# A two-layer decoder step: the norm before the feed-forward product rebuilt, layer 1's first norm begun inside the last product, sample rows in four column groups

### What is the reference?

```python
def rmsnorm(x, g):
    xf = x.astype(F32)
    y = xf * lax.rsqrt(jnp.mean(xf * xf, axis=-1, keepdims=True) + EPS) * g.astype(F32)
    return y.astype(x.dtype)

# in layer(x, i, ...):
    h = rmsnorm(x, norm_mix[i])
    ...                                  # projections, token mixer, memory attention
    x = x + jnp.concatenate([tok, mo], axis=-1) @ w_out[i]
    gu = rmsnorm(x, norm_ffn[i]) @ w_ffn_in[i]
    g, u = jnp.split(gu, 2, axis=-1)
    x = x + (jax.nn.silu(g) * u) @ w_ffn_out[i]      # D_MODEL 1024, D_FF 2816
```

### What does the change do?

The norm before the feed-forward product forms T1, T2 and T3 straight from the transposes in PSUM (gain and subtraction in one VectorE operation per 128 columns) instead of storing the gained rows first; VectorE takes over the last tile's low parts and that of T4 from GpSimd, and ScalarE scales the next tile before it makes the high parts. TensorE runs the first two up products among the last transposes. `sample_down` writes four column groups of 256 into one PSUM bank half instead of two of 512. The stored rows of the gated product are fetched ahead of the last row-sum store and weight load. Layer 1's first norm starts on ScalarE during layer 0's last down product, with VectorE scaling its rows; the last product's adds go bank by bank, and the output is stored in column halves.

```diff
+LAST = [2, 3, 0, 1]
...
+                def row_sum_and_load(c):
+                    store_row_sum(c - 1)
+                    sp.wait_ge(y_stored, 16 * ((NCH - 1) * L + c))
+                    down_load(c)
-                        store_row_sum(c - 1)
-                        sp.wait_ge(y_stored, 16 * ((NCH - 1) * L + c))
-                        down_load(c)
+                        if c < NCH - 1:
+                            row_sum_and_load(c)
...
                     x_load(1, 0, k) if k < 8 else None
+                    if k == 2:
+                        row_sum_and_load(NCH - 1)
...
-            for half in range(2):
-                sp.wait_ge(down_added, DOWN_ADDED[7] + DOWN_ADDED[7 if half else 5])
-                for i in range(4 * half, 4 * half + 4):
-                    sp.dma_start(y_prompt[0, i * P:(i + 1) * P, :], x[:, i, :]).then_inc(stored_y, 16)
-                if half == 0:
-                    sp.wait_ge(sample_added, 2 * 3)
-                    sp.dma_start(y_sample.rearrange("b t d -> (b t) d"), x[0:TS, NPT, :]).then_inc(stored_y, 16)
+            sp.wait_ge(down_added, DOWN_ADDED[7] + DOWN_ADDED[5])
+            for i in range(4):
+                sp.dma_start(y_prompt[0, i * P:(i + 1) * P, :], x[:, i, :]).then_inc(stored_y, 16)
+            sp.wait_ge(sample_added, 2 * 5)
+            sp.dma_start(y_sample.rearrange("b t d -> (b t) d"), x[0:TS, NPT, :]).then_inc(stored_y, 16)
+            for n in range(2):
+                for q, j in enumerate(LAST):
+                    i = 4 + j
+                    sp.wait_ge(down_added, DOWN_ADDED[7] + DOWN_ADDED[6] + (q + 1 if n else 0))
+                    sp.dma_start(y_prompt[0, i * P:(i + 1) * P, 512 * n:512 * n + 512], x[:, i, 512 * n:512 * n + 512]
+                                 ).then_inc(stored_y, 16)
             sp.wait_ge(stored, 16 * NSTORE)
-            sp.wait_ge(stored_y, 16 * NT)
+            sp.wait_ge(stored_y, 16 * (NT + 4))
...
+                        if t == -2 and second:
+                            y_lo_done(act, 0, 6 * NK - 1)
...
-                            act.wait_ge(sample_added, 3)
+                            act.wait_ge(sample_added, 5)
                         else:
-                            act.wait_ge(down_added, DOWN_ADDED[7])
+                            act.wait_ge(down_added, DOWN_ADDED[5 if t < 4 else 7])
                         norm_in(r0 + i, src, m)
                     if i >= 2:
                         _, m, dst, c0 = srcs[i - 2]
+                        if i == 2 and second:
+                            act.wait_ge(dP, NSLOT)
                         norm_hi(r0 + i - 2, dst, c0, m)
-                    if i < len(srcs) and second:
-                        src, m, dst, c0 = srcs[i]
-                        norm_rows(r0 + i, src, m)
                     if mem:
...
-                        wait(act, zV, pair_of(L, i), "t3")
-                        for o in ("T2", "T3", "T1"):
-                            hi(o, c, n)
-                        ins = nc.scalar.activation(top["B22"][0][:, :, c:c + n], stage["B22", 1][:, :, c:c + n], ACT.Copy)
+                        wait(act, zV, pair_of(L, i), "t2")
+                        hi("T2", c, n)
+                        hi("T1", c, n)
+                        wait(act, zV, pair_of(L, i), "b22")
+                        hi("B22", c, n)
+                        wait(act, nG, r, "g1")
+                        ins = hi("T3", c, n)
                     ins.then_inc(nH.sem, 1)
 
                 for p in range(NT + 2):
                     if p < NT:
                         act.wait_ge(x_added, first * OUTG + 2 * p + 2)
                         norm_up_in(r0 + p, ORD[p], rows(ORD[p]))
-                    if p >= 2:
+                    if p >= 2 and ORD[p - 2] < 4:
                         his(p - 2)
                     if p < NT:
                         i, m, r = ORD[p], rows(ORD[p]), r0 + p
                         wait(act, nV, r, "rstd")
                         A(xnf[0:m, r % 2, :], x[0:m, i, :], ACT.Copy, nX, r, "xn", scale=nrstd[0:m, r:r + 1])
+                    if p >= 2 and ORD[p - 2] >= 4:
+                        his(p - 2)
+                    if p == NT - 1:
+                        for q in (1, 3):
+                            w_hi_of(NCH * L, 0, q, NK * L + 1)
+                        wait(act, uP, NCH * L, "p0")
+                        act.wait_ge(out_ready, OUTG * FOUT0[L])
+                        A(P1S, ps[:, 4:6, 0:HC // 2], ACT.Copy, uA, NCH * L, "c1")
                 wait(act, nT, r0 + NT - 1, "tr")
...
-                    act.wait_ge(down_added, DOWN_ADDED[7])
+                    act.wait_ge(sample_added, 5)
+                    act.wait_ge(spilled, 32 * NCH)
...
-                        for o in ("B22", "T2", "T3", "T1"):
+                        for o in ("T2", "T1", "B22", "T3") if p < NT - 1 else ("T1",):
                             ins = sub_(top[o][1][:, :, c:c + n], stage[o, 1][:, :, c:c + n],
                                        top[o][0][:, :, c:c + n].bitcast(F32))
                     ins.then_inc(nP.sem, 1)
                     if i == NPT:
                         middle()
-                wait(pool, zA, L, "t4")
-                sub_(top["T4"][1], stage["T4", 1], top["T4"][0].bitcast(F32)).then_inc(zP.sem, 1)
+                    if p == NT - 3:
+                        end()
...
-                        if not second:
-                            wait(dve, nV, r, "rstd")
-                            V_.tensor_scalar(xn[0:m, r % 2, :], srcs[i][0][0:m], nrstd[0:m, r:r + 1], None,
-                                             ALU.mult).then_inc(nX.sem, 1)
+                        wait(dve, nV, r, "rstd")
+                        V_.tensor_scalar(xn[0:m, r % 2, :], srcs[i][0][0:m], nrstd[0:m, r:r + 1], None,
+                                         ALU.mult).then_inc(nX.sem, 1)
+                    if i == 1 and second:
+                        second()
...
-                def gains(p):
+                def half_one(p):
                     i, m, r = ORD[p], rows(ORD[p]), r0 + p
+                    c, n = (P * i, P) if i < 4 else (HS0, HS1)
                     wait(dve, nT, r, "tr")
                     for z in range(2):
                         src = ps[:, 2 * (r % 2) + z, 0:4 * m].rearrange("p (k t) -> p k t", k=KH)
-                        g = col(gain + KH * z, KH).unsqueeze(2)
-                        if i < 4 or i == NPT:
-                            c, n = (P * i, P) if i < 4 else (HS0, HS1)
-                            ins = tt(stage["T3", z][:, :, c:c + n], src[:, :, 0:n], g.to_broadcast([P, KH, n]))
-                        if i >= 4:
-                            c, n = (HS1 + P * (i - 4), P) if i < NPT else (0, HS1)
-                            ins = tt(stage[("T1", 0) if z == 0 else ("B22", 1)][:, :, c:c + n],
-                                     src[:, :, m - n:m], g.to_broadcast([P, KH, n]))
-                        ins.then_inc(nG.sem, 1)
-
-                def sums(p):
-                    i, r = ORD[p], r0 + p
+                        ins = tt(stage["T3", z][:, :, c:c + n], src[:, :, 0:n],
+                                 col(gain + KH * z, KH).unsqueeze(2).to_broadcast([P, KH, n]))
+                        if i < NPT or z == 1:
+                            ins.then_inc(nG.sem, 1)
+
+                def half_two(p, between):
+                    i, m, r = ORD[p], rows(ORD[p]), r0 + p
                     c, n = (HS1 + P * (i - 4), P) if i < NPT else (0, HS1)
                     at_ = lambda o, z: stage[o, z][:, :, c:c + n]
+                    src = [ps[:, 2 * (r % 2) + z, 0:4 * m].rearrange("p (k t) -> p k t", k=KH)[:, :, m - n:m] for z in range(2)]
                     a = pair_of(L, i)
-                    wait(dve, nG, r, "g1")
-                    tt(at_("T1", 1), at_("T1", 0), at_("T3", 0), ALU.subtract).then_inc(zV.sem, 1)
+
+                    def gained_less(out, z, b):
+                        for k in range(KH):
+                            ins = stt(out[:, k], src[z][:, k], col(gain + KH * z + k), b[:, k], ALU.mult, ALU.subtract)
+                        return ins
+
+                    wait(dve, nT, r, "tr")
+                    if i == NPT:
+                        wait(dve, nG, r, "g0")
+                    else:
+                        wait(dve, nG, r - 1, "g1")
+                    gained_less(at_("T1", 1), 0, at_("T3", 0)).then_inc(zV.sem, 1)
                     wait(dve, zV, a, "t1")
-                    tt(at_("T2", 1), at_("B22", 1), at_("T1", 1), ALU.subtract).then_inc(zV.sem, 1)
+                    gained_less(at_("T2", 1), 1, at_("T1", 1)).then_inc(zV.sem, 1)
+                    between()
+                    tt(at_("B22", 1), src[1], col(gain + KH, KH).unsqueeze(2).to_broadcast([P, KH, n])).then_inc(zV.sem, 1)
                     wait(dve, zV, a, "t2")
-                    tt(at_("T4", 1), at_("T2", 1), at_("T3", 1), ALU.subtract).then_inc(zV.sem, 1)
```

(141 more changed lines are left out.)

11 lines of the change are left out of this document (4 added, 7 removed).

### Where does the old version spend its time?

The page is one execution under the profiler, slowest core; times in us unless marked ns, Lnnn a source line. Parts: engine busy times, 40 slices in busy tenths (PEclk is TensorE's granted clock), DMA queues, the critical chain, the costliest instruction groups (busy, mean ns, idle before and its releaser), DMA issues. The chain is left out here.

```text
span 2816.7 us, 43725 instructions
## 1 busy us (share of the span) xinstructions
PE 2571.2 (91%) x17008; PEld 2285.1 (81%) x17008; DVE 1318.6 (47%) x2220; ACT 965.6 (34%) x1782; POOL 1085.2 (39%) x782
## 2 busy tenths in 40 slices
PE   5889999999679999999996878888859999999998
PEld 5769999999479999997885768767549999998886
DVE  4243544354532233227883352655562232224886
ACT  4431122121532222224446342544552222222443
POOL 5003322233377777762004201100177777775000
PEclk8899999999789999999997899999879999999999
DMA  4221011110113333336431221101002433335352
GB/s 141 60 61 54 16 54 54 39 32 23 46 53 105 117 110 108 102 103 213 149 103 48 68 83 30 24 8 57 24 15 94 122 102 108 104 123 191 117 172 81
DMA packets 238926, 233.33 MB, mean 83 GB/s; under 512 B 24865, under 2 KB 180705, under 8 KB 238753
## 3 DMA queue, kind: packets, MB, share of 16 engines
q1 hardware_dynamic: 234624, 227.23, 26.0%
q10 hardware_dynamic: 4160, 4.19, 0.5%
HBM read 188.05 MB, written 45.35 MB: 83 GB/s over the span
## 5 line engine op out<-in xcount | busy, mean ns | idle before, releaser
L790 POOL TENSOR_TENSOR w_lo<-w_raw,w_hi 128x1024 fp32r<-128x1024 f32 x62 | 146.5, 2370 | 993.3 <-ACT w_hi L786 993.3
L1284 POOL TENSOR_TENSOR w_ring_l<-w_sum,w_ring_h 128x512 fp32r<-128x512 f32 x176 | 245.8, 1397 | 125.4 <-ACT w_ring_h L1056 125.4
L2438 PE MATMUL ps<-up_T_0dt.float32r,w_ring_h 128*128 128x264 f32 x1408 | 288.0, 286 | 6.5 <-POOL w_ring_l L1284 4.9
L2438 PE MATMUL ps<-up_T_1dt.float32r,w_ring_h 128*128 128x264 f32 x1408 | 286.8, 285 | 0.0
L2438 PE MATMUL ps<-up_T_0dt.float32r,w_ring_l 128*128 128x264 f32 x1408 | 286.6, 285 | 0.0
L1420 DVE TENSOR_TENSOR up_u<-ps,up_p 128x528 f32<-128x528 f32 x88 | 62.3, 708 | 444.3 <-PE ps L2438 444.3
L2494 PE MATMUL ps<-w_ring_h,x_ring_h 128*128 128x512 f32 x616 | 245.8, 399 | 10.5 <-DVE x_ring_l L1420 10.5
L2494 PE MATMUL ps<-w_ring_l,x_ring_h 128*128 128x512 f32 x616 | 245.2, 398 | 0.0
L2494 PE MATMUL ps<-w_ring_h,x_ring_l 128*128 128x512 f32 x616 | 245.2, 398 | 0.0
L1284 POOL TENSOR_TENSOR w_ring_l<-w_block,w_ring_h 128x512 fp32r<-128x512 f32 x132 | 169.9, 1288 | 186.3 <-ACT w_ring_h L1056 186.3
L2438 PE MATMUL ps<-up_B_0dt.float32r,w_ring_h 128*128 128x264 f32 x1056 | 222.5, 292 | 21.0 <-ACT up_p L814 21.0
(11 more groups left out here) (293 smaller groups left out, 5402.5 us busy)
## 6 DMA issues: line engine op xcount, KB each, us to landing
w_block<-in_w_ffn_in_dram SPq DMA_DIRECT2D x176, 256.0 KB, 4.8
w_down_rows<-in_w_ffn_out_dram SPq DMA_DIRECT2D x44, 512.0 KB, 3.6
gated_rows<-gated SPq DMA_DIRECT2D x88, 256.0 KB, 2.3
x<-gated_rows SPq DMA_DIRECT2D x88, 256.0 KB, 6.5
y_stream<-in_w_ffn_out_dram SPq DMA_DIRECT2D x68, 256.0 KB, 2.8
w_raw<-in_w_in_hgrn_dram SPq DMA_DIRECT2D x52, 256.0 KB, 4.5
y_keep<-in_w_ffn_out_dram SPq DMA_DIRECT2D x44, 256.0 KB, 5.2
w_down_row_sums<-w_down_rows SPq DMA_DIRECT2D x42, 256.0 KB, 2.0
```

The lines of the kernel that those rows point to most:

```text
L790: nc.gpsimd.tensor_tensor(slot(1, s), raw[:, z, :], slot(0, s).bitcast(F32), ALU.subtract).then_inc(w_lo, 1)
L1284: return nc.gpsimd.tensor_tensor(out, a, b, ALU.subtract)
L2438: ins = mmul(ps[:, b0 + g, 0:HC // 2], ring[a][r][:, P * k:P * k + P], xo[b][:, k, HC // 2 * g:HC // 2 * g + HC // 2], start=UP_START[q] a ...
```

### How fast was the old version?

| what | value |
|---|---|
| time, median of 3 runs | 2810.47 us (2810.0 to 2812.73) |
| the profiled execution | 2818.5 us, span 2816.7 us |
| mean granted TensorE clock | 0.946 |
| TensorE (PE) busy | 2571.2 us, 91% of the span |
| VectorE (DVE) busy | 1318.6 us, 47% |
| GpSimd (POOL) busy | 1085.2 us, 39% |
| ScalarE (ACT) busy | 965.6 us, 34% |

### What was expected?

TensorE was taken to bound the kernel, with gains only where it waits: norms 30, sample product 18, layer 1's first norm 12, end 4, together 64 us, so about 2746 us; predicted 2748 us, range 2724 to 2780 us.

### What happened to the run time?

Run time went down by 2.7%.

The kernel after takes 2734.09 us (median of 4 runs, 2732.3 to 2735.76), the kernel before 2810.23 us in the same comparison: ratio 0.973, 95% interval 0.9713 to 0.9746, or 76 us less. The profiled execution took 2735.76 us with a span of 2733.9 us, 82.8 us shorter than that of before.

A forecast was written before the change was run, and what follows sets the result against it.

The forecast's parts named there:

- The norms: Both layers' feed-forward norms: the first product of sums starts 15 us sooner in each layer, 30 us together.
- The third: Feed-forward norms: two products run earlier, one of three gains behind the 30 us, not sized by itself.
- The second: Feed-forward norms: the last low parts move to VectorE, one of three gains behind the 30 us, not sized by itself.
- The step that failed: Layer 1's feed-forward norm: VectorE's chain over tiles 4 to 7, then GpSimd's low parts, sets the first product of sums.
- The sums from PSUM: Feed-forward norms: reading PSUM directly shortens VectorE's sums, which take 1.64 us beside GpSimd's work; part of the 30 us.
- The sample product: Small sample product: eight records in four groups take some 0.6 us instead of 1.05 us; about 18 us over 44 windows.
- Layer 1's first norm: Layer 1's first norm: most of TensorE's 8.64 us idle goes, a lighter ScalarE loop adds a little; 12 us.
- The end: Kernel's end: 2.48 us adds overlap the last product, half of 6.7 us of stores goes earlier; 4 us.

### Why was the prediction right, and where its reasons were not?

The measured change is 76 us, 2810.23 to 2734.09 us; the forecast was 62 us, and 2734 us lay inside its range. The main cause is the rebuilt feed-forward norm: alone, on the kernel before, it took 30 us off (2781.25 against 2811.0 us). Next is the sample product in four column groups: with its four products put into two groups, the kernel took 2754.15 us, 20 us more. The rest is layer 1's first norm (12.1 us in the traces), the start of the two down products (7.4 us) and the end (6.3 us).

- *The norms, forecast 30 us, measured 30 us alone; in the traces 16.0 us in layer 0 (18.1 less 2.1 given back) and 17.0 us in layer 1.* The size was right, the reasons only in part, so that 30 us came out is partly luck. The prediction had VectorE's chain over tiles 4 to 7 set the start, with GpSimd's low parts behind it, and named three gains: shorter sums read from PSUM, the last low parts moved to VectorE, and two products run earlier. The third was not borne out as far as it was tested: with the first product also put behind the last transposes the kernel took 2733.66 us, since it only fills time in which TensorE waits for GpSimd anyway (that ScalarE copies its result earlier was not undone). The second is worth 9.3 us: with all low parts of the last tile on GpSimd again, and the first product of sums waiting for all of them, the kernel took 2743.41 us. As much again, 9.5 us, came from a part of the diff that the prediction did not price: T4's low part on VectorE and the weights' low parts made ahead of the last tiles; with both put behind them it took 2743.59 us. For the shorter sums and for scaling the next tile's rows earlier on ScalarE the traces leave 8.3 us of layer 1's 17.0 us: 2.1 us ahead of tile 4's first sum, 4.7 us from tile 4 to tile 7 and 1.5 us in tile 7's sums; no run undid them by themselves.
- *The step that failed: that VectorE's chain sets the start of the first product of sums.* It did up to the last tile's last sum, but 13.3 us lay behind that, on ScalarE and GpSimd, and 8.7 us of these went. In the kernel after GpSimd works without a pause for the 25.1 us up to that product (without one from 751.45 us on in layer 0), so still shorter sums on VectorE could hardly bring it forward; fewer jobs on GpSimd might, for one the four sums of weights that take 5.5 us of it (not run).
- *The sums from PSUM.* In the kernel before a sum of two SBUF operands took 0.67 to 0.69 us in GpSimd's pauses (and once beside its work), and 1.56 to 1.75 us otherwise beside GpSimd's work; four operations of 128 columns with one operand in PSUM take 1.12 to 1.13 us at all four tiles, with GpSimd at work throughout. The Trainium skill, on the page "SBUF — State Buffer", section "Who interferes with whom", states that a VectorE instruction with two SBUF inputs contends with a GpSimd instruction that reads SBUF, and one with at most one SBUF input, outside VectorE's two-port modes, does not; the traces agree with these numbers. The gain per tile is small because some of the old sums took the short time.
- *The sample product, forecast 18 us, measured 20 us when undone.* It fell from 1.05 to 0.64 us, and a window from 21.62 to 21.21 us. That the groups run side by side was read from another product's rate before the change, and it held. The Trainium skill, on the page "TensorE: Matmul & The Clock Gate", Part 3, states that outputs in distinct column groups let products run at the same time; the run with two groups agrees, 1.06 us for the same eight records.
- *Layer 1's first norm, forecast 12 us: 12.1 us in the traces.* The largest wait of TensorE before its row tiles' transposes fell from 8.64 to 1.9 us and the step per tile from 3.35 to some 2.9 us. No run undid it.
- *The end, forecast 4 us: 6.3 us in the traces,* from 9.6 to 3.3 us between the last product and the end. The term was mis-sized in the stores: from the last add to the end it was 7.0 us and is 2.5 us, 4.5 us less where half of 6.7 us was counted, and the adds, which now overlap with the product bank by bank, give 1.8 us.
- *Left out of the sum: the queue's order.* The stored rows fetched first take a wait of 3.5 us (layer 0) and 4.1 us (layer 1) from the start of the down product; 0.44 us is left. With the old order the kernel took 2741.29 us and that wait was 5.77 and 5.55 us. This and the end are most of the 14 us by which the gain was underestimated.
- *Given back:* in layer 0 the first product of sums now follows an idle gap of 8.05 us and its first records take 0.81 us instead of 0.48 us, because the clock granted from 770 to 780 us is 0.64, the lower of the two levels (1.2 GHz) for part of it; that is the 2.1 us.

### What carries over to other kernels?

When a stage is a relay of several engines, measure its tail behind the last item of the busiest engine apart from the step per item: here half of the norm's gain was what another engine still had to do behind that item, and in which order, and a TensorE product moved ahead was worth nothing as long as that engine released the next one. Small products that leave column groups empty gain from more groups, not from being shorter. A queue that feeds the next stage should carry that stage's first data ahead of stores and loads that are needed later.

### What did the runs show of the hardware?

- Four column groups of 32 took 0.64 us for eight records, two groups 1.06 us for the same eight, and 1.05 us for four records of twice the columns; each single record lasts nearly the same in both arrangements (medians 391 and 379 ns).
- With two products that begin an accumulation in one bank and group, the sample rows came out changed. The Trainium skill, on the page "PSUM — Partial Sum Buffer", section "Terms", states that the product that begins an accumulation clears the marks of what was written (not the data) in the whole bank, over the groups of 32 partitions that it writes. A lost share of the sum would fit that, but no run here tested the rule by itself.
- Layer 1's work begun early has a price on VectorE. While GpSimd made two low parts of weights (5.22 us), two subtractions of the last down product took 2.85 and 2.89 us instead of 0.69 us, in the kernel after:

```profile
1452.69 5.22 POOL L803 TENSOR_TENSOR w_lo<-w_raw,w_hi 128x1024 fp32r<-128x1024 f32 x2 [184.33 <-ACT w_hi L799]
1452.79 2.85 DVE L1443 TENSOR_TENSOR x_ring_l<-x_ring_sum,x_ring_h 128x512 fp32r<-128x512 f32 x1
...
1455.57 2.89 DVE L1443 TENSOR_TENSOR w_ring_l<-y_stream,w_ring_h 128x512 fp32r<-128x512 f32 x1
```

  TensorE lost only 0.52 us to it, at the slot of 1458.60 us.
